# Products into an unread bank in eleven long waits of TensorE

## What was changed

`awake` issues products of one 128-column weight tile with 256 columns into a bank, each with start and stop, and nobody reads them. It is called in eleven places, with 12 to 56 products at each, 360 in all. At three norms 8 products run ahead of the wait for `rs_std` and 48 behind it. In one `tile_T` they run between the 16 products with `wh` and the wait for `wl`; in the other places they run just ahead of a wait.

```diff
--- before.py
+++ after.py
@@ -493,7 +493,19 @@
 
                 mm(ps[:, b, 0:384], wh[:, j, 0:P], x2[:, 15].rearrange("p s t -> p (s t)")[:, 0:384], start=True, stop=True)
 
-            def tile_T(b, reader="a", x_h=xh, x_l=xl, spare=None, spare_at=1):
+            def awake(n, b, row=xh[:, 15, :]):
+
+                reserve(b)
+                for _ in range(n):
+                    mm(reg(b), row[:, 0:P], row, start=True, stop=True)
+
+            def awake_till_std(count, row, b=7):
+
+                awake(8, b, row)
+                pe.wait_ge(S["rs_std"], count)
+                awake(48, b, row)
+
+            def tile_T(b, reader="a", x_h=xh, x_l=xl, spare=None, spare_at=1, late=0):
 
                 reserve(b)
                 o = reg(b)
@@ -507,6 +519,8 @@
                     if spare is not None and kc0 == 8 * spare_at:
                         reserve(spare)
                         wide(j, spare)
+                    if late and kc0 == 0:
+                        awake(late, 7, yh[:, 15, :])
                     low()
                     for kc in range(kc0, kc0 + 8):
                         c = slice(kc % 8 * P, (kc % 8 + 1) * P)
@@ -671,14 +685,17 @@
             lru_gates(1)
             lru_tiles(3)
             lru_gates(2)
+            awake(36, 6, yh[:, 15, :])
             lru_gates(3)
             normed_x()
 
             for h in range(4):
                 tile_T(0)
                 tile_T(1)
+                if h == 0:
+                    awake(18, 7, yh[:, 15, :])
                 turn_V(0, 4)
-                tile_T(0)
+                tile_T(0, late=0 if h else 32)
                 fill_gate(4 * h)
                 staged(0)
                 for m in range(2):
@@ -773,6 +790,7 @@
 
             residual("out", KC)
             sum_squares()
+            awake_till_std(2, xkh[:, 0, :])
             normed_x()
             marks["ffn"] = k.n["full_v4"], k.n["full_v5"]
             for f in range(2):
@@ -793,6 +811,7 @@
                     m = mm(reg(0), g_sq[:, kc, :], tmp[:, kc, :],
                            start=kc == 0, stop=kc == KC - 1)
             m.then_inc(*k.up("full_v0"))
+            awake_till_std(3, xkh[:, 0, :])
             normed_x()
 
             def dil_finish(hh):
@@ -841,6 +860,7 @@
             compress(0)
             tile_T(0)
             small_turn(7, 48, "a")
+            awake(20, 2)
             pe.wait_ge(*k.next("cmp_hid"))
             pe.wait_ge(S["small_in"], 32)
             reserve(7)
@@ -911,6 +931,7 @@
             tile_T(0)
             nsa_turn()
             tile_T(1)
+            awake(28, 0)
             staged(2, 3, 4, 5, 7)
             nsa_values(1)
             tile_T(0)
@@ -934,6 +955,7 @@
             for u in range(4, 8):
                 fill_up(u)
 
+            awake(22, 6)
             residual("out2", KC)
             normed_x()
             tile_T(0)
@@ -982,9 +1004,11 @@
             turn_probs([2, 3], 4)
             turn_V(1, 2, vt2)
             cross_values(1)
+            awake(12, 0)
             residual("xo", 4)
 
             sum_squares()
+            awake_till_std(7, xkh[:, 0, :])
             normed_x()
             pe.wait_ge(S["keys_in"], 16)
 
@@ -1032,6 +1056,7 @@
                 if c >= ROUTE_ROW:
                     for t in range(2):
                         route(2 * (c - ROUTE_ROW) + t)
+            awake(24, 7)
             residual("v0", HALF)
             for b in range(8):
                 tile_T(b % 2, spare=None if b else 7)
```

## The program it belongs to

```python
def first_block(x, ...):
    u = rms_norm(h, norm_mix[l]);  z = u @ w_in[l]
    ya = diff_attention(...)                    # 4 heads
    yb = rg_lru_branch(bxin, bgate, ...)        # convolution, two gates, a linear recurrence
    yc = forgetting_attention(...)
    yd = sliding_window_sink_attention(...)
    mixed = sum(gates[:, :, n] * (branches[n] @ w_branch[l, n]) for n in range(4))
    h = h + mixed @ w_out[l]
    v = rms_norm(h, norm_ffn[l])
    h = h + (jax.nn.silu(v @ w_ffn_gate[l]) * (v @ w_ffn_up[l])) @ w_ffn_down[l]
    return rms_norm(h, norm_final)

def second_block(x, mem, ...):
    n = rmsnorm(h, norm_mix[l]);  proj = n @ w_in[l]
    y_a = dilated_attention(...)
    y_b = nsa_attention(...)                    # compressed, selected and window keys
    mix = gates[:, :, 0] * (y_a @ w_up_a[l]) + gates[:, :, 1] * (y_b @ w_up_b[l])
    h = h + mix @ w_out[l]
    h = h + memory_cross_attention(rmsnorm(h, norm_x[l]), rmsnorm(mem, norm_mem[l]), ...)
    h = h + peer(rmsnorm(h, norm_ffn[l]), ...)  # 16384 experts, product keys, top 16
    return rmsnorm(h, norm_final)
```

## The kernel as it stood

| what | before |
|---|---|
| median of 3 runs | 4073.14 us (4069.05 to 4073.7) |
| the profiled execution | 4076.05 us, span 4074.3 us |
| mean granted TensorE clock | 0.988 |
| TensorE products (PE) | 3974.4 us busy, 98%, 33844 |
| VectorE (DVE) | 2375.4 us busy, 58% |
| ScalarE (ACT) | 2064.8 us busy, 51% |
| chain that ended last | PE 95%, DVE 3%, ACT 2%, issue 1% |

### Its profile

One profiled execution on the slowest core, in us unless ns is written; L12 is line 12 of the kernel. 1 busy time (PEld: TensorE's weight loads), 2 busy tenths in 40 slices (PEclk: granted clock), 3 DMA queues, 4 the chain that ended last, 5 costly groups with the idle time before them and its releaser, 6 DMA issues.

```text
span 4074.3 us, 82431 instructions
## 1 busy us (share of the span) xinstructions
PE 3974.4 (98%) x33844; PEld 3926.3 (96%) x33844; DVE 2375.4 (58%) x3435; ACT 2064.8 (51%) x3120; POOL 43.9 (1%) x65
## 2 busy tenths in 40 slices
PE   7999999999999999999999998999999999999998
PEld 7999999999999998999999998999999999999998
DVE  7555565554444556544665666997765555555555
ACT  6554554455555444444554444447754444444443
POOL 1000000000000000000000000000000000000000
PEclk9999999999999999999999999999999999999999
DMA  4545455545555555443434444555555556665553
GB/s 176 186 166 175 168 182 180 191 159 189 193 196 192 190 196 181 166 164 117 145 135 166 166 155 140 182 196 179 176 196 195 194 187 217 216 212 190 194 190 130
DMA packets 111188, 726.07 MB, mean 178 GB/s; under 512 B 11296, under 2 KB 11424, under 8 KB 29184
## 3 DMA queue, kind: packets, MB, share of 16 engines
q1 hardware_dynamic: 105904, 701.55, 50.0%
q0 software_dynamic: 5072, 21.50, 1.6%
HBM read 712.52 MB, written 10.49 MB: 177 GB/s over the span
## 4 chain that ended last, share of the span: by engine, by line
PE 95%; DVE 3%; ACT 2%; issue 1%; POOL 0%; DVEq 0%; POOLq 0%; ACTq 0%
PE ps L505 19%; PE ps L513 19%; PE ps L506 19%; PE ps L564 9%; PE ps L566 9%; PE ps L571 9%; PE ps L1009 1%; PE ps L534 1%; PE ps L628 1%; PE ps L535 1%; PE ps L536 1%; PE ps L593 1%; PE ps L646 1%; DVE wl L1687 1%; ACT wh L1071 1%
## 5 line engine op out<-in xcount | busy, mean ns | idle before, releaser
L1687 DVE TENSOR_TENSOR wl<-raw,wh 128x1024 fp32r<-128x1024 f32 x1328 | 1618.5, 1226 | 1470.5 <-ACT wh L1071 1465.0
L1071 ACT ACTIVATE wh<-raw 128x1024 fp32r<-128x1024 f32 x1328 | 1403.1, 1061 | 1764.9 <-PE ps L564 607.5
L505 PE MATMUL ps<-x,wh 128*128 128x256 f32 x6656 | 1592.5, 281 | 28.3 <-DVE x L1746 16.7
L506 PE MATMUL ps<-x,wh 128*128 128x256 f32 x6656 | 1577.0, 279 | 0.0
L505 PEld LDWEIGHTS ps<-x,wh 128*128 128x128 f32 x6656 | 1262.2, 190 | 37.8 <-issue 31.5
L506 PEld LDWEIGHTS ps<-x,wh 128*128 128x128 f32 x6656 | 1261.8, 190 | 0.6
L513 PE MATMUL ps<-x,wl 128*128 128x256 f32 x6656 | 903.6, 279 | 4.3 <-DVE wl L1687 4.3
L513 PEld LDWEIGHTS ps<-x,wl 128*128 128x128 f32 x6656 | 829.3, 189 | 4.5 <-DVE wl L1687 4.5
L564 PE MATMUL ps<-xkh,wh 128*128 128x256 f32 x3328 | 779.6, 277 | 9.4 <-DVE xkl L1698 8.4
L566 PE MATMUL ps<-xkl,wh 128*128 128x256 f32 x3328 | 778.8, 277 | 0.0
L564 PEld LDWEIGHTS ps<-xkh,wh 128*128 128x128 f32 x3328 | 626.9, 188 | 10.8 <-DVE xkl L1698 9.3
(11 more groups left out here) (369 smaller groups left out, 2358.9 us busy)
## 6 DMA issues: line engine op xcount, KB each, us to landing
raw<-in_w_in SPq DMA_DIRECT2D x184, 1024.0 KB, 4.8
raw<-in_expert_u SPq DMA_DIRECT2D x128, 1024.0 KB, 4.7
raw<-in_expert_v SPq DMA_DIRECT2D x128, 1024.0 KB, 4.7
raw<-in_w_ffn_gate SPq DMA_DIRECT2D x44, 1024.0 KB, 4.7
raw<-in_w_ffn_up SPq DMA_DIRECT2D x44, 1024.0 KB, 4.7
raw<-in_w_ffn_down SPq DMA_DIRECT2D x44, 1024.0 KB, 4.7
raw<-in_w_out SPq DMA_DIRECT2D x32, 1024.0 KB, 4.7
raw<-in_w_branch SPq DMA_DIRECT2D x16, 1024.0 KB, 5.0
```

Of the source, the lines that this page charges most:

```text
L505: begin(mm(o, wh[:, j, c], x_h[:, kc, :], start=kc == 0, stop=False), kc % 8 == 0)
L506: mm(o, wh[:, j, c], x_l[:, kc, :], start=False, stop=False)
L1071: f(wh[:, u % 4, 0:width], raw[:, ring, c:c + width], ACT.Copy).then_inc(*k.up("hi"))
L1687: v.tensor_tensor(wl[:, u % 4, 0:width], raw[:, ring, c:c + width], wh[:, u % 4, 0:width].bitcast(F32), ALU.subtract).then_inc(*k.up("lo"))
```

## Measured

Change in run time: -0.35%.

| what | before | after |
|---|---|---|
| median | 4072.61 us (4067.44 to 4073.7, 7 runs) | 4055.69 us (4054.78 to 4059.71, 7 runs) |
| ratio, after to before | | 0.9965, 95% interval 0.9956 to 0.9974 |
| the profiled execution | 4076.05 us, span 4074.3 us | 4054.78 us, span 4053.0 us |
| mean granted clock | 0.988 | 0.997 |
| products, TensorE busy | 33844, 3974.4 us | 34204, 3991.3 us |

The kernel is faster by 0.35%: 14.3 us of 4072.6, with the interval 10.6 to 17.9 us. The ratio goes by the means of the seven runs, 4070.9 and 4056.8 us; the medians differ by 16.9 us. The two profiled executions differ by more, 21.3 us, and the experiments show why.

What follows compares the result with a forecast made beforehand. TensorE was taken to bound the kernel, its products busy for 98% of the span. Gains at the filled waits summed to 28 us, less 4 us struck off: 4073 - 24 = 4049 us, 4042 to 4061 us for 8 in 10.

Steps and rivals of the forecast that it cites:

- That the products fit into the holes: At all eleven places: added products, 0.12 to 0.14 us each, stay off the path if they end before the data.
- The strongest way to the other side: Clock falls in the holes anyway; products at about 0.24 us overshoot, 4 to 5 us late per norm: 4086 us, little weight.
- the first head's third tile: Recurrence, first head: filling the wait gives back half of the low-clock stretch behind it, 2.7 us.
- Half of each low-clock stretch as its price: Behind each filled wait: the gain is half of the stretch at low clock that follows.
- The expert residual: At the expert residual: half of the low-clock stretch behind the wait comes back, 1.7 us.
- The norms: Three waits for the normed x: 2.7 us at the feed-forward's norm, an estimated 4 us for the other two together.
- 4 us of the whole for the thin feed: Deducted from 28 us: x arrives in quarters, so the clock may fall after the products; some products may end late.
- The recurrence: First head: 2.7 us at its third tile plus 1 us at the wait before the last gates.
- the last gates: Wait before the last recurrent gates: 1 us gained, because VectorE sets the end behind it.
- The sparse attention and the compression: End of the sparse attention 6.7 us, compression 6 us: half of the low-clock stretch behind each wait.

## Afterwards

### Why the prediction had the direction, and where its sum was too large

**The main cause.** The kernel became faster because TensorE hardly falls to the lower clock (1.2 GHz) any more when it runs dry. Between the first product and the last, the clock was low for 79 to 89 us in three profiles of the kernel before, and for 10.2 us in the one after. The timed runs say the same: the mean granted clock was 0.996 to 0.998 in all seven of the changed kernel, and 0.987 to 0.990 in 42 of the kernel before. At the end of the sparse attention, work of 13.5 us at a granted clock of 0.52 became 7.4 us at 1.00. The measured gain is 14.3 us, interval 10.6 to 17.9, to 4055.69 us; predicted were 24 us and 4049 us, in a range of 4042 to 4061 us.

**That the products fit into the holes: right at ten of the eleven places.** A product was put at 0.12 to 0.14 us; 20 of them took 2.65 us and 28 took 3.52 us, and TensorE was idle for 0.24 and 0.21 us more before it went on. The strongest way to the other side, products at the low clock that overshoot, occurred at one place, the first head's third tile: there 32 products, the first of them at the low clock, took 4.51 us and ended about 1 us behind the data. At two places it was shown at full size: with narrow float32 products of 30 columns that took 6.7 and 9.4 us in holes of 2.8 and 3.6 us, the kernel was 7.3 us slower than before. That way had been given little weight because the clock falls only where TensorE is idle or thinly fed, and the added products are solid work. The runs do not bear the first half of that out: in the narrow series just named the clock fell after 2.3 and 2.8 us without a gap, and in the changed kernel it fell among the compression's own 30-column products, in a window of 8.00 us through which TensorE was busy.

**Half of each low-clock stretch as its price: right where TensorE sets the pace, wrong at the norms.** The expert residual was put at 1.7 us and gave 1.6. The norms were put at 6.7 us together and gave 2.2. The failed step was that the low-clock stretch behind the first share of x was all taken as TensorE's own work. VectorE hands x over in four shares, and with the clock at 1.00 through the second norm, TensorE waited 1.58 and 0.83 us for the second and third share, where it had waited 0.71 us and not at all. What the clock gave was given to a wait. I had struck off 4 us of the whole for the thin feed, for another reason, that the clock might fall there; it did at the first norm (mean 0.66 over the 4.6 us from the second share on), not at the second. With products at the three norms alone, 34.1 us at low clock were gone from these places (13.7, 10.2 and 10.2 in each profile of the kernel before, none in that kernel), for a gain of 2.3 us by the traces; part of that low clock lay in the waits themselves (before the first norm's x, 4 us at 0.50 without a product), where there was no work to slow.

**The recurrence: 3.7 us were counted, and 1.3 came.** 1 us was allowed at the last gates because VectorE sets the end behind them, and 2.7 us at the first head's third tile. Against the first profile the changed kernel was 2.6 us ahead at 80.6 us into the span, behind the added products at the gates. By 95 us nothing of that was left: the 18 products of the second series and a wait of 2.45 us for ScalarE behind them took it, so that the gates gave nothing. Behind that wait the clock fell for 3.4 us, and so the 32 products in the third tile ended about 1 us late, as said above. The stretch behind them gave 2.4 us against the first profile, close to the 2.7, but the late end had cost nearly 1 us of that.

**The sparse attention and the compression: sized from one execution.** They were put at 6.7 and 6 us, half of 13.5 and 12 us at low clock in the one profile at hand. In two more profiles of the unchanged kernel the stretch behind the sparse attention's last wait was 3.4 and 10.2 us instead of 13.7, so that the change is worth 5.9, 1.6 or 4.6 us there, depending on the execution it is compared with. That profile was of an execution of 4076.05 us, above all seven timed runs. With the products kept at these two places alone, the kernel gained 5.7 us (2.0 to 9.4), where the first profile had promised 11. The runs of that kernel also lie within 1.9 us, those of the kernel before within 8.1 us; as those of the whole change lie within 4.9 us, it is not shown that the filled waits narrow the spread. At the compression less than the 6 us came in any case, as the clock fell again in the stage's own 30-column products, for 3.4 us.

The Trainium skill, page "TensorE: Matmul & The Clock Gate", section "What's actually happening", says that the monitor behind the clock runs on its own and is not reset by the kernel, so that the same kernel shows a different number of slow products from run to run. The three profiles of the unchanged kernel agree: 3.4, 10.2 and 13.7 us at low clock behind the same wait of 3.6 us.

**What was not forecast.** At 1842 us the clock fell in all three profiles of the kernel before and in neither the changed kernel nor the kernel with products at the three norms alone; nothing was added there, and 1.7 us was gained. That the earlier work moved the wait in time is the likely reason; it was only argued.

**What stays open.** Whether the products must be wide. Narrow ones without a gap let the clock fall 2.3 and 2.8 us into a long series. Yet 10 and 14 of them, just filling the two holes, made the kernel 4.5 us faster (0.8 to 8.1), which is not told apart from the 5.7 us of the wide ones. The mean clock read 0.990 in all eleven runs of that kernel and 0.990 to 0.991 with the wide ones, against 0.987 to 0.990 in the kernel before, which speaks for the narrow ones too. One profile cannot decide it, since with nothing at all in the same hole of 3.6 us the clock once stayed at 1.00.

### What to carry to other kernels

A wait of a few microseconds costs TensorE twice, by its length and by what runs behind it at half the clock; filling it with unread products that end just before the data buys the second part only. Count that part where TensorE alone sets the pace behind the wait; where another engine hands over the data in shares, the gain turns into waits for them. Profile the unchanged kernel more than once before pricing a stretch at low clock, since the same wait may leave 3 or 14 us of it.

### What the runs showed of the hardware that was not expected

At a granted clock of 1.00 the products of 256 columns run at two paces. The same stretch of work in the first and in the third profile of the kernel before:

```profile
2203.00:2233.00 30.00, 30.00 (x257) 30.00 (x256) 16.99 (x22) 14.00 (x17) 0.00 (x0) 1.00 0.56 189
```

```profile
2200.00:2230.00 30.00, 30.00 (x267) 30.00 (x266) 16.96 (x22) 14.73 (x19) 0.00 (x0) 1.00 0.59 204
```

That is 0.117 against 0.112 us per product, with the clock at 1.00 in both, and it accounts for 1.2 us in these 30 us. Which pace a stretch has differs between executions, so this adds to the spread that the clock makes; what sets it was not found. At the low clock the products of the second norm follow each other by 0.21 us. The Trainium skill, page "TensorE: Matmul & The Clock Gate", section "Back-to-back issue gap", gives the columns divided by 1.2 GHz there, as an estimate 0.213 us for 256, and the trace agrees with its 0.21 us. At the full clock the estimate by that section's rule is 0.109 us; the trace has 0.112 to 0.118 us, and the measurement decides.

A series of 30-column float32 products did not raise the clock for 7 us (the compression before, 0.50 from 1880.9 to 1892.9 us), and it fell 2.3 and 2.8 us into two series of them without a gap.
